# First projection: first units emptied between the squares, sums moved by three units; in the recurrence, one tile's inner products moved into the samples' update

## The diff under test

In the first layer ScalarE now makes squares 0 to 3, empties units 0 to 3 (with which it also rounds the third granule), makes squares 4 to 7, and empties units 4 and 5 between the two functions of the lower bounds. PE makes the sums before unit 8 and not before unit 5. The second layer's projection keeps its order. In both layers PE makes the third tile's inner products, `intra(2)`, between the samples' updates of heads 2 and 3 and not after them. The instructions are the same ones.

```diff
-        def bounds_scalar(act):
+        def bounds_exp(act):
             act.wait_ge(sem("lb_centred"), 1)
             act.activation(lbt[:, 16:24], lbt[:, 16:24], ACT.Exp).then_inc(sem("lb_exp"), 1)
+
+        def bounds_ln(act):
             act.wait_ge(sem("lb_ready"), 1)
             act.activation(lbt[:, 32:40], lbt[:, 32:40], ACT.Ln).then_inc(sem("lb_ln"), 1)
...
-                        if u == 5 and l == 0:
+                        if u == 8 and l == 0:
                             sum_features()
...
                 def _(act):
-                    if l == 0:
-                        begin_scalar(act, S1)
-                        split_hi(act, S1, 1, flat(1), 0)
-                    else:
-                        ...
-                    for c in range(KC):
-                        square(act, "n1", sq1, c)
-                    if l:
-                        split_hi(act, S1, 1, flat(1), 0)
-                    norm_logs(act, "n1")
...
+                    if l == 0:
+                        begin_scalar(act, S1)
+                        split_hi(act, S1, 1, flat(1), 0)
+
+                        for c in range(KC // 2):
+                            square(act, "n1", sq1, c)
+                        for u in range(4):
+                            keep_features(u)
+                        for c in range(KC // 2, KC):
+                            square(act, "n1", sq1, c)
+                    else:
+                        ...
+                        for c in range(KC):
+                            square(act, "n1", sq1, c)
+                        split_hi(act, S1, 1, flat(1), 0)
+                    norm_logs(act, "n1")
...
+                    if l == 0:
+                        bounds_exp(act)
+                        keep_features(4)
+                        keep_features(5)
+                        bounds_ln(act)
...
-                    for u in range(NF // 2):
+                    for u in range(0 if l else 6, NF // 2):
                         keep_features(u)
...
-                    def sample_updates(s):
+                    def sample_updates(s, *heads):
                         pe.wait_ge(sem("hg_s_kd_kept"), 1)
                         pe.wait_ge(sem("hg_apart"), HH)
-                        for h in (2 * s, 2 * s + 1):
+                        for h in heads:
...
-                    sample_updates(0)
+                    sample_updates(0, 0, 1)
...
-                    sample_updates(1)
+                    sample_updates(1, 2)
                     intra(2)
+                    sample_updates(1, 3)
                     inter(2)
```

More of the change, by code:

```diff
@@ L756, in _ @@
                 def _(act):
-                    if l == 0:
-                        begin_scalar(act, S1)
-                        split_hi(act, S1, 1, flat(1), 0)
-                    else:
-                        for c in range(KC):
-                            for n in chunk_parts(c):
-                                act.activation(S1.ah[:, c, n], XT[:, c, n], ACT.Copy, scale=attn_gain(c)).then_inc(sem("n1_hi"), 1)
-                    for c in range(KC):
-                        square(act, "n1", sq1, c)
-                    if l:
-                        split_hi(act, S1, 1, flat(1), 0)
-                    norm_logs(act, "n1")
[L769 to L773, removed]
                     def next_hi(i):
@@ L790, in keep_features @@
                             next_hi(i)
+                    if l == 0:
[9 more added lines that the diff above has]
+                        for c in range(KC):
+                            for n in chunk_parts(c):
+                                act.activation(S1.ah[:, c, n], XT[:, c, n], ACT.Copy, scale=attn_gain(c)).then_inc(sem("n1_hi"), 1)
+                        for c in range(KC):
+                            square(act, "n1", sq1, c)
+                        split_hi(act, S1, 1, flat(1), 0)
+                    norm_logs(act, "n1")
+                    act.activation(rstd[:, :], rstd[:, :], ACT.Exp, scale=-0.5).then_inc(sem("n1_rstd"), 1)
+                    step(act, act.activation(rtok, bank[0][:, HALF:HALF + TT], ACT.Ln, bias=eps, scale=1.0 / DM), "act_done")
+                    step(act, act.activation(rtok, rtok, ACT.Exp, scale=-0.5), "act_done")
+                    if l == 0:
[3 more added lines that the diff above has]
+                        bounds_ln(act)
                     def keep_tokens(G, x):
```

## The program it belongs to

```python
def rms_norm(x, g):
    return x * rsqrt(mean(x * x, axis=-1) + EPS) * g

h = rms_norm(x, attn_norm_g[l])
(q, k_cmp, v_cmp, k_slc, v_slc, k_win, v_win, gate_pre,
 hq, hf, hi, hg) = split_proj(h @ w_in[l])
...
# hgrn2, chunks of 32 tokens, 4 heads of 128 x 128
a = where(causal, einsum('bnhcd,bnhsd->bnhcs', qe, ke), 0.0)
o_intra = einsum('bnhcs,bnhse->bnhce', a, vh)
def step(S, inp):
    qe_n, kd_n, v_n, dec_n = inp
    o_n = einsum('bhcd,bhde->bhce', qe_n, S)
    S = dec_n[..., None] * S + einsum('bhcd,bhce->bhde', kd_n, v_n)
    return S, o_n
```

## Where the time went without the edit

| | |
|---|---|
| time, median of 3 runs | 1931.42 us (1931.35 to 1932.34) |
| profiled execution | 1936.47 us, span 1934.7 us |
| PE / PEld busy | 1864.5 us (96%) / 1716.4 us (89%) |
| VectorE / ScalarE / GpSimd busy | 1136.5 / 785.3 / 663.4 us |
| PE busy, 20 to 40 us / 40 to 60 us / 60 to 80 us | 18.68 / 17.67 / 20.00 us |
| PE clock granted, 218 to 221 us / 224 to 227 us / 230 to 235 us | 1.00 / 0.50 / 1.00 |

### Its profile

How to read it: one execution, slowest core, us unless ns; L and a number is a source line. 1 busy time by engine, 2 the same in 40 slices (tenths; PEclk the granted TensorE clock), 3 DMA queues, 4 the chain that set the end, 5 groups by cost and what they waited for, 6 DMA issues and landing times. The chain is left out here.

```text
span 1934.7 us, 37770 instructions
## 1 busy us (share of the span) xinstructions
PE 1864.5 (96%) x15441; PEld 1716.4 (89%) x15441; DVE 1136.5 (59%) x1856; ACT 785.3 (41%) x1551; POOL 663.4 (34%) x451
## 2 busy tenths in 40 slices
PE   7999899999899999999999999999989999999999
PEld 7988567997799999999999875689958999999998
DVE  5588785655545555455538878846564455545454
ACT  5564474544443131313146635745344322323131
POOL 1432554320233333333323334634103333333331
PEclk9999999999999999999999999999998999999999
DMA  5221522235322222222222224232462222222221
GB/s 164 88 68 44 174 70 75 71 106 177 88 88 88 88 67 86 88 88 88 66 81 70 73 66 145 61 95 73 124 175 69 85 88 88 75 79 88 88 85 52
DMA packets 196073, 175.68 MB, mean 91 GB/s; under 512 B 11405, under 2 KB 189375, under 8 KB 195775
## 3 DMA queue, kind: packets, MB, share of 16 engines
q1 hardware_dynamic: 195794, 173.25, 29.6%
q10 hardware_dynamic: 108, 0.03, 0.0%
HBM read 162.63 MB, written 10.62 MB: 90 GB/s over the span
## 5 line engine op out<-in xcount | busy, mean ns | idle before, releaser
L446 POOL TENSOR_TENSOR WX<-RAW,WX 128x2048 fp32r<-128x2048 f32 (+1 forms) x46 | 210.8, 4583 | 367.5 <-ACT WX L442 367.5
L2770 DVE TENSOR_TENSOR sq<-sq 128x288 f32<-128x288 f32 x128 | 156.6, 1228 | 198.1 <-ACT sq L2735 198.1
L446 POOL TENSOR_TENSOR m_wl<-RAW,m_wh 128x2048 fp32r<-128x2048 f32 x36 | 165.2, 4589 | 313.2 <-ACT m_wh L442 313.2
L456 PE MATMUL bank<-UH,m_wh 128*128 128x288 f32 x640 | 188.8, 295 | 0.0
L458 PE MATMUL bank<-UH,m_wl 128*128 128x288 f32 x640 | 188.5, 295 | 0.0
L457 PE MATMUL bank<-UL,m_wh 128*128 128x288 f32 x640 | 188.4, 294 | 0.0
L456 PE MATMUL bank<-UH,WX 128*128 128x288 f32 x576 | 170.4, 296 | 0.0
L458 PE MATMUL bank<-UH,WX 128*128 128x288 f32 x576 | 170.2, 295 | 0.0
L457 PE MATMUL bank<-UL,WX 128*128 128x288 f32 x576 | 170.1, 295 | 0.0
L2789 DVE TENSOR_TENSOR OT<-bank,rstd 128x288 f32<-128x288 f32 x128 | 58.2, 455 | 186.1 <-PE bank L458 186.1
L2792 DVE TENSOR_TENSOR XT<-XT,OT 128x288 f32<-128x288 f32 x128 | 157.1, 1227 | 4.4
(11 more groups left out here) (412 smaller groups left out, 5319.8 us busy)
## 6 DMA issues: line engine op xcount, KB each, us to landing
RAW<-in_w_up SPq DMA_DIRECT2D x32, 1024.0 KB, 5.3
RAW<-in_w_down SPq DMA_DIRECT2D x32, 1024.0 KB, 5.0
RAW<-in_w_in SPq DMA_DIRECT2D x19, 1024.0 KB, 5.1
R<-in_cache_nsa_kv SPq DMA_DIRECT2D x128, 64.0 KB
HT<-in_cache_nsa_kv SPq DMA_DIRECT2D x128, 64.0 KB, 2.7
RAW<-in_w_in SPq DMA_DIRECT2D x8, 792.0 KB, 4.5
R<-in_cache_nsa_kv SPq DMA_DIRECT2D x48, 128.0 KB, 2.3
out<-R SPq DMA_DIRECT2D x10, 512.0 KB, 5.1
```

The lines of the kernel that those rows point to most:

```text
L446: eng.tensor_tensor(S.granule(S.wl, i, w)[:, k], S.granule(S.raw, i, w)[:, k], S.granule(S.wh, i, w)[:, k].bitcast(F32), ALU.subtract).the ...
L456: pe.matmul(out, wh[:, c, cols], ah[:, c, n], start=(c == 0), stop=False)
L2770: dve.tensor_tensor(relu[n % 4], relu[n % 4], relu[n % 4], ALU.mult).then_inc(sem("relu_squared"), 1)
```

## Measured

New time over old: 0.998, so close to no change.

| | before | after |
|---|---|---|
| time, median of 22 runs each | 1931.99 us (1928.36 to 1934.93) | 1927.79 us (1923.24 to 1933.54) |
| ratio, 95% interval | | 0.998 (0.9972 to 0.9988) |
| span of the profiled execution | 1934.7 us | 1926.4 us |
| PE / PEld busy | 1864.5 / 1716.4 us | 1860.0 / 1713.5 us |
| VectorE / ScalarE / GpSimd busy | 1136.5 / 785.3 / 663.4 us | 1139.0 / 785.1 / 663.3 us |

The change made the kernel faster by 4.2 us. Executions of one kernel differ by 10 us and more, so the two profiled spans, 8.3 us apart, are two draws and not the effect.

What follows compares the result with a forecast made beforehand. PE was taken to set the time where the change acts. From 1931.4 us, 4.2 us for the projection's waits and 1.2 us for the recurrence's clock came off, giving 1926.0 us; range 1923.2 to 1928.6 us.

Steps and rivals of the forecast that it cites:

- main part: First layer's projection: reordering removes all three PE waits, 3.65 us, and unit 8 starts near 45.4 instead of 49.74 us.
- The size of the first part: First projection: 3.65 us of waits plus about 0.2 us of filling the array at each restart, some 4.2 us.
- That it would last: After the first projection's early units: VectorE's chain and the loads move with these units, so the gain was expected to last.
- The fourth granule's remainder: First projection: ready near 57.3 us, ahead of unit 12 at about 58.1 us, a margin of 0.8 us.
- A step that missed without harm: First projection: VectorE's additions, estimated to end at 37.6 us, are done before the sums at about 43.3 us.
- The term that failed: Recurrence: inner products fill PE's 0.85 us wait; first layer's clock may stay up, 2.4 us at even odds, 1.2 on average.
- Half of the step: Second layer's recurrence: nothing lasting, as PE waits for VectorE's samples' states 5.9 us later, longer by what was saved.
- The other half: First layer's recurrence: a filled gap, or only another phase, may keep the clock up, 2.4 us at about even odds.
- such a form: Recurrence: the old clock fall stays and one is added in the second layer's same stage; 1929.6 us, no difference.

## Afterwards

### Why the prediction was right in its main part and wrong in one term

**Main cause, shown.** The kernel is faster because TensorE no longer stands still three times in the first layer's projection. Before, it waited 1.32 us for the sum of squares, 1.64 us for ScalarE to empty a bank, and 0.69 us for the third granule's remainder. Afterwards it waited for none of them. From unit 4 to unit 8 it took 14.67 us instead of 19.20, and to the start of the recurrence 4.45 us less. With this part of the change alone the kernel took 1927.7 us beside 1932.2 at the same mean clock (0.9913 and 0.9910), and in a second comparison 1926.4 beside 1933.1. The whole change gave 1927.8 beside 1932.0.

**The size of the first part.** The prediction had 3.65 us of waits and an estimated 0.2 us for each restart, 4.2 us in all; the trace has 4.53 us to unit 8, which leaves 0.3 us for each of the three restarts. That it would last was right too: 4.45 us were left at the recurrence, 150 us later. VectorE's chain and the transfers moved along. The fourth granule's remainder was forecast for 57.3 us with a margin of 0.8 us; it was ready at 58.03 us in an execution that ran 0.98 us later from the start, 1.1 us ahead of the matmuls that need it.

**A step that missed without harm.** VectorE's additions of the squares were to end at 37.6 us. They ended at 42.52 us, which is 3.9 us past the estimate when the 0.98 us are taken off. One addition took 4.61 us instead of 0.76, as GpSimd's 4.59 us subtraction had begun 0.6 us before it; with the granule rounded after the squares, no addition met it and the four took 3.14 us instead of 7.00. The sums at 44.24 us were still 1.7 us behind them, so the time didn't change (1928.2 us for that variant). In the kernel before GpSimd stood idle during these additions; the new order brought the two together, and the prediction's estimate left that out. The Trainium skill, in GPSIMD Engine Reference, section Specifications, lists GpSimd's SBUF interfaces as shared with VectorE, with contention for VectorE instructions that run in a 2-port perf mode or have two SBUF inputs. The addition's two inputs and its 4.61 us agree with that.

**What made the order work.** ScalarE's reorder without moving the sums lost: with the sums before unit 5, TensorE waited 7.63 us for the additions, ran the sums and most of unit 5 at half clock, and the one run took 1944.0 us. The prediction's reasoning, that the sums must stand behind the additions' end, was right.

**The term that failed.** The second part moves the third tile's inner products into TensorE's 0.85 us wait in the recurrence. The prediction took 1.2 us off for it: an even chance that the filled gap would keep the first layer's clock up, worth 2.4 us. That gain didn't come. With the moved inner products alone the kernel took 1935.6 us beside 1932.2, ratio 1.0014 (1.0004 to 1.0024). Put on the projection's part they gave nothing either: the whole change gained 4.2 us where the projection's part gained 4.5, and in a comparison side by side it was 2.45 us slower, with intervals that overlap. Half of the step was right: at full clock it takes 12.3 to 12.4 us in either order from the last half of the samples' updates to the attention's first scores, because the wait that ends this stretch is for VectorE's states, and TensorE's 0.85 us come back as 0.81 us before the last prompt update, where it had waited 0.18. The other half was wrong: the clock fell behind the new wait as well. Over eight profiled executions with two layers each, this stretch had a fall in 5 of 10 cases with the moved products and in 3 of 6 without. A clean first layer in the whole change's first profiled execution (2.35 us shorter) was one draw; its second layer lost 1.27 us. The prediction named such a form, the old fall kept and one added in the second layer, and the profiled execution of the moved products alone had a fall in both layers.

**What stays open.** Why the moved inner products alone cost 3 us isn't shown. The traces have no added wait for them beyond what moved, and the loss goes with a lower mean clock: 0.9894 in 12 runs against 0.9910 in 25, about 3.1 us by an estimate. The executions with the new projection have no such difference (0.9921, 0.9914 and 0.9913 with the moved products, 0.9913 and 0.9924 without). Of the 2.45 us between the whole change and its first part in the comparison side by side, a rival is the start of the execution, ahead of every changed instruction: it took 31.52 and 31.77 us to unit 4 in the whole change's two profiled executions and 29.10 and 29.19 us in the first part's.

**Why the number fell into the range.** 1926.0 us was 1.8 us too low. The kernel before took 1932.0 us in the comparison and not 1931.4, which is 0.6 us; the first part gave 4.5 us, 0.3 more than its term; and with the second part the gain was 0.3 us smaller where 1.2 us of gain were expected, which is 1.5 us. The errors partly cancelled, and the even chance had kept the failed term small.

### What to carry to other kernels

When an engine late in a chain (here ScalarE) owes a busy TensorE two things, order its work by when each is first needed, and move the consumer that can wait (here the sums) behind work that is already fed. The two belong together: the first alone cost 11.8 us here, and the second alone would have left both engines waiting for each other. Ask also what the new order brings side by side: GpSimd's subtraction had been clear of VectorE's additions before. Filling a gap is worth something only if nothing further on ends on the same producer: follow the producer (VectorE's states) to the next wait before counting it. A clock fall seen once behind a gap is no basis for a gain, as another gap can bring it in the next execution. And where executions of one kernel spread over 10 us, compare the time between two marks around the changed work.

### What the runs showed of the hardware

- A VectorE instruction with two inputs in SBUF that started while GpSimd's 128x2048 subtraction ran was held until just past its end: the 128x576 addition took 4.61 us instead of 0.76, and a 128x512 product 4.64 us instead of the 0.69 us of the kernel before. The instructions that followed GpSimd's end had their usual durations. A copy with one input met the same: 128x40 in 1.83 us, from 26.98 to 28.81 us in the kernel before, where a GpSimd subtraction ran until 28.76; the same copy in the second layer took 0.18 us.
- In a wait of 7.63 us TensorE's granted clock went to 0.50 of 2.4 GHz, which is 1.2 GHz. In the recurrence with its short matmuls it did so in 8 of 16 cases, each time behind a wait of 0.81 to 0.85 us, and two executions of one kernel differed in this (13.61 and 12.33 us for the same stretch). That the wait brings the fall isn't shown by this.
- Executions of one kernel spread over 10 us (1923.24 to 1933.54). Stretches of the same instructions between two marks were far steadier: 161.69 to 161.77 us in five executions of three kernels.
